# The sparse-attention mixer of the last layer as one block, with 40 attention bundles in place of 64 windows

**Profiler page.** How to read it: one execution, slowest core, us unless ns; L and a number is a source line. 1 busy time by engine, 2 the same in 40 slices (tenths; PEclk the granted TensorE clock), 3 DMA queues, 4 the chain that set the end, 5 groups by cost and what they waited for, 6 DMA issues and landing times. The chain is left out here.

```text
span 2527.3 us, 30968 instructions
## 1 busy us (share of the span) xinstructions
PE 2334.6 (92%) x13050; PEld 1771.6 (70%) x13050; DVE 1008.6 (40%) x1727; ACT 739.4 (29%) x1241; POOL 152.9 (6%) x189
## 2 busy tenths in 40 slices
PE   6999999889999999983989999999987998999997
PEld 3545555868888778883777888878764556788885
DVE  2022366343333337556134423423336653442433
ACT  2123211232222224314133423322114552431331
POOL 0004100000000000011000000000013440000000
PEclk8999999799999999986589999999987999999999
DMA  7140014012132113000022222212210004122210
GB/s 300 67 191 34 1 68 155 28 76 86 74 117 100 51 67 129 38 34 1 15 99 88 100 92 85 90 70 100 73 29 1 1 2 166 67 100 100 100 67 34
DMA packets 17114, 195.88 MB, mean 78 GB/s; under 512 B 2000, under 2 KB 3152, under 8 KB 5072
## 3 DMA queue, kind: packets, MB, share of 16 engines
q1 hardware_dynamic: 15824, 189.67, 19.9%
q10 hardware_dynamic: 1152, 4.23, 0.4%
HBM read 189.70 MB, written 2.10 MB: 76 GB/s over the span
## 5 line engine op out<-in xcount | busy, mean ns | idle before, releaser
L1698 DVE TENSOR_TENSOR wsp_mlp<-ring,wsp_mlp 128x1024 fp32r<-128x1024 f32 x128 | 156.9, 1226 | 437.5 <-ACT wsp_mlp L1660 437.5
L1660 ACT CAST wsp_mlp<-ring 128x1024 fp32r<-128x1024 f32 x128 | 134.3, 1049 | 348.7 <-PE psum L1645 344.3
L1642 PE MATMUL psum<-hs_mlp,wsp_mlp 128*128 128x512 f32 x512 | 201.4, 393 | 8.1 <-DVE hs_mlp L1531 8.1
L1642 PE MATMUL psum<-acts_mlp,wsp_mlp 128*128 128x512 f32 x512 | 202.4, 395 | 0.0
L1644 PE MATMUL psum<-hs_mlp,wsp_mlp 128*128 128x512 f32 x512 | 201.1, 393 | 0.0
L1645 PE MATMUL psum<-hs_mlp,wsp_mlp 128*128 128x512 f32 x512 | 200.9, 392 | 0.0
L1644 PE MATMUL psum<-acts_mlp,wsp_mlp 128*128 128x512 f32 x512 | 199.2, 389 | 0.0
L1645 PE MATMUL psum<-acts_mlp,wsp_mlp 128*128 128x512 f32 x512 | 199.2, 389 | 0.0
L1698 DVE TENSOR_TENSOR wsp_ffn<-ring,wsp_ffn 128x1024 fp32r<-128x1024 f32 x66 | 80.9, 1226 | 237.3 <-ACT wsp_ffn L1660 237.3
L424 PE MATMUL psum<-hsev,wspev 128*128 128x512 f32 x672 | 157.3, 397 | 3.9 <-DVE wspev L404 3.9
L424 PEld LDWEIGHTS psum<-hsev,wspev 128*128 128x128 f32 x672 | 128.9, 192 | 31.9 <-DVE wspev L404 4.7
(11 more groups left out here) (423 smaller groups left out, 3930.3 us busy)
## 6 DMA issues: line engine op xcount, KB each, us to landing
ring<-weights SPq DMA_DIRECT2D x85, 2048.0 KB, 8.1
ring<-weights SPq DMA_DIRECT2D x3, 1024.0 KB, 4.8
xT<-xin SPq DMA_DIRECT2D x2, 1024.0 KB, 7.0
cst<-consts ACTq DMA_DIRECT2D x1, 1841.0 KB, 13.9
ring<-weights SPq DMA_DIRECT2D x1, 1280.0 KB, 5.2
mixT<-ctxin ACTq DMA_DIRECT2D x1, 1024.0 KB, 15.3
ring<-weights SPq DMA_DIRECT2D x2, 512.0 KB, 3.4
arena<-arena_low SPq DMA_DIRECT2D x8, 128.0 KB, 2.4
```

What stands on the lines that cost most here:

```text
L1642: pe.matmul(tile_bank(g, j), w_hi, src[:, 0, k0 + i, :], start=(first and i == 0), stop=False)
L1660: act.copy(wsp[:, q % 2, 0, :], raw_view(q)).then_inc(s["w_hi"], 1)
L1698: dve.tensor_tensor(wsp[:, q % 2, 1, :], raw_view(q), wsp[:, q % 2, 0, :].bitcast(F32), ALU.subtract).then_inc(s["w_lo"], 1)
```

**Timings so far.**

| | us |
|---|---|
| time, median of 3 runs | 2525.43 (2520.01 to 2526.04) |
| span of the profiled execution | 2527.3 |
| TensorE busy | 2334.6 (92%) |
| VectorE busy | 1008.6 (40%) |
| ScalarE busy | 739.4 (29%) |
| GpSimd busy | 152.9 (6%) |

**Computes.**

```python
def compress_blocks(x, pos, w1, w2):
    ...
    blk = jnp.concatenate([ch[:, i:i + n_cmp] for i in range(r)], axis=2)
    blk = blk + pos[None, None, :, None, :].astype(x.dtype)
    blk = jnp.moveaxis(blk, 3, 2).reshape(b_sz, n_cmp, g_sz, CMP_BLOCK * d)
    return jax.nn.silu(blk @ w1) @ w2

def nsa_mixer(h, w_in, cmp_pos, cmp_k_w1, cmp_k_w2, cmp_v_w1, cmp_v_w2, w_out):
    q, k_c, v_c, k_s, v_s, k_w, v_w, gl = jnp.split(h @ w_in, _split_points(sizes), axis=-1)
    gates = jax.nn.sigmoid(gl.astype(f32)).reshape(b_sz, t_len, n_g, hpg, 3)
    q_r = apply_partial_rope(q, cos, sin)
    kc_blk = compress_blocks(k_c, cmp_pos, cmp_k_w1, cmp_k_w2).astype(f32)
    vc_blk = compress_blocks(v_c, cmp_pos, cmp_v_w1, cmp_v_w2).astype(f32)
    ...
        p_c = masked_softmax(jnp.einsum('bqghd,bcgd->bghqc', qn, kc_blk), cmp_end[None, :] <= t[:, None])
        o_c = jnp.einsum('bghqc,bcgd->bqghd', p_c, vc_blk)
        ...
        p_s = masked_softmax(jnp.einsum('bqghd,bgqkd->bghqk', qr, k_sel), (kpos <= t[:, None])[:, :, None])
        p_w = masked_softmax(jnp.einsum('bqghd,bkgd->bghqk', qr, kwin), m_w)
        o = g[..., 0:1] * o_c + g[..., 1:2] * o_s + g[..., 2:3] * o_w
    return out @ w_out
```

**Patch.** The four blocks and the projection behind them become one block without barriers. The column groups are reordered so that compressed keys and values come first. Shift copies, rotation, compression and the compressed scores are put between the units of the later projection groups, and the compressed softmax beside the last group, spread over ScalarE, VectorE and GpSimd; the position vector is added to the blocks on GpSimd, and the first compression layer has the blocks as stationary operand (16 products of 256 columns for keys and 16 for values, in place of 32 and 32 of 155). The attention runs in 40 bundles, five for each pair of heads, each of 4 key blocks for 2 heads: segments (branch, query block, offset) are packed into 512 columns. The product with the compressed values is done once for each pair and head over 512 columns. The probabilities are tracked for each head by itself. The weights of the output projection are claimed in the same block, and its first splits run within the last bundles. The second compression weights are loaded to a place of their own; transposed probabilities lie in a ring slot.

```diff
-    out += [("gl", 8 * 48)] + [(f"od{i}", SLOT) for i in range(5)]
-    out += [("kw1", SLOT), ("vw1", SLOT), ("cw2", 256)]
+    out += [("gl", 8 * 48), ("od0", SLOT), ("od1", SLOT), ("kw1", SLOT), ("od2", SLOT), ("vw1", SLOT)]
+    out += [("od3", SLOT), ("od4", SLOT), ("nsa", 0)]
...
+        def projection(names, src, gate, hs, wsp, ready=None):
...
+        BUNDLES = (((0, 0, 0), (0, 2, P)), ((1, 0, 0), (1, 2, P)), ((0, 1, 0), (1, 1, 2 * P)), ((0, 3, 0),), ((1, 3, 0),))
...
+        odo = projection(["odo0", "odo1"], mixT, None, hs, wsp, lambda act, k: act.wait_ge(pv_out, k + 1))
...
+                for n in range(4):
+                    sync.wait_ge(t_out, n + 1)
+                    for half in range(2):
+                        src = kvc[64 * half:64 * half + 64, n, :]
+                        g = 2 * n + half
+                        sync.dma_start(shifted[0:64, g, :], src).then_inc(shift_set[n // 2], 16)
+                        sync.dma_start(shifted[64:P, g, 0:T - 1], src[:, 1:T]).then_inc(shift_set[n // 2], 16)
+                feed(sync)
...
+                def compress(kv):
+                    pe.wait_ge(t_out, 5)
+                    pe.wait_ge(weight_landed[cw1[kv] % RING], landed(cw1[kv]))
+                    pe.wait_ge(blk_set, 2 * kv + 2)
+                    w = ring[:, cw1[kv] % RING, :].rearrange("p (l n) -> p l n", l=16)
+                    NC = NG * NB_CMP
+                    for l in range(16):
+                        last = pe.matmul(psum[0:NC, 4 * 512 + 256 * kv:4 * 512 + 256 * kv + 256],
+                                         blk[:, BLK * kv + NC * l:BLK * kv + NC * (l + 1)], w[:, l, :],
+                                         start=(l == 0), stop=(l == 15))
+                    last.then_inc(h_done, 1)
...
+                    elif q == 16:
+                        before = {j: (lambda j: lambda: pe.wait_ge(cs_out, j + 1))(j) for j in range(4)}
+                    unit(pe, q, before)
+                    if q == 8:
+                        compress(0)
+                    if q == 9:
+                        turn(0)
+                    elif q == 10:
+                        turn(1)
+                        turn(2)
+                        compress(1)
+                    elif q >= 11:
+                        turn(q - 8)
+                    if q == 11:
+                        turn_hidden()
+                    if q == 13:
+                        second_weights()
+                    if q == 15:
+                        cmp_scores()
...
+                scores(0)
+                turn_cmp(0)
+                scores(1)
+                turn_cmp(1)
+                for b in range(NB):
+                    if b + 2 < NB:
+                        scores(b + 2)
+                    if b >= 1:
+                        values(b - 1)
+                    turn_probs(b)
+                values(NB - 1)
+                odo.on_pe(pe)
...
             @block.scalar
             def _(act):
...
+                for b in range(NB):
+                    if b % NBP == 1 and b >= NBP:
+                        store(b // NBP - 1)
+                    if b + 2 < NB:
+                        exps(b + 2, 0)
+                    out(b)
+                    if b + 2 < NB:
+                        exps(b + 2, 1)
+                    if b in (32, 36):
+                        odo.high(act, (b - 32) // 4)
+                store(7)
+                odo.on_act(act, 2)
...
             @block.vector
             def _(dve):
...
+                for b in range(NB):
+                    if b + 2 < NB:
+                        lows(b + 2)
+                    if b + 1 < NB:
+                        inverse(b + 1, 1)
+                    out(b)
+                    if b + 2 < NB:
+                        inverse(b + 2, 0)
+                    if b in (33, 37):
+                        odo.low(dve, (b - 33) // 4)
+                odo.on_dve(dve, 2)
...
             @block.gpsimd
             def _(pool):
...
+                blocks_of(0)
+                blocks_of(1)
+                for r in range(8):
+                    cosine(r)
+                mask(0)
+                cosine(8)
+                mask(1)
+                cosine(9)
+                less(0)
+                cosine(10)
+                less(1)
+                scale(0)
+                cosine(11)
+                scale(1)
...
-        n1.close()
-        project(["odo0", "odo1"], mixT, None)
```

More of the change, by code:

```diff
@@ L10 @@
 import math
+from collections import namedtuple
 from contextlib import ExitStack
@@ L359, in program, with split_products @@
         f_at = dict.fromkeys(f_names, 0)
-        def split_products(names, src, hs, wsp, tokens=(), gain=None, flip=0):
+        def split_products(names, src, hs, wsp, tokens=(), gain=None, flip=0, between=None, ready=None):
             s, b0 = f_sems, dict(f_at)
@@ L368, in split_products @@
             for g, name in enumerate(names):
+                if between is not None:
+                    between(g)
                 raw.append(claim(name))
@@ L405, in low, with unit @@
                                   ALU.subtract).then_inc(s["w_lo"], 1)
[L407 removed]
+            def unit(pe, q, before={}):
                 g, u = q // 4, q % 4
@@ L413, in unit @@
                     out = bank(4 * ((g + flip) % 2) + j)
-                    if j == 3 and before_last is not None:
-                        before_last()
+                    if j in before:
+                        before[j]()
                     for i in range(2):
@@ L1423, in _ @@
                 def _(pe):
[L1424 to L1435, removed]
+                    steps.on_pe(pe)
                 @block.scalar
                 def _(act):
[L1439 to L1445, removed]
+                    steps.on_act(act)
                 @block.vector
                 def _(dve):
[L1449 to L1461, removed]
+                    steps.on_dve(dve)
                 @block.sync
@@ new lines, in program, with segments, stat2 @@
+        cs_max, cs_sum, cs_inv, cs_gain = (past[:, 574 + 64 * i:638 + 64 * i] for i in range(4))
+        pairs2 = [(t, j) for t in range(2) for j in range(4)]
+        BUNDLES = (((0, 0, 0), (0, 2, P)), ((1, 0, 0), (1, 2, P)), ((0, 1, 0), (1, 1, 2 * P)), ((0, 3, 0),), ((1, 3, 0),))
+        NBP = len(BUNDLES)
+        NB = NBP * len(pairs2)
+        st2 = past[:, 830:830 + 12 * NB]
+        later = inv_h
+        def segments(b):
+            return BUNDLES[b % NBP]
+        def stat2(b, kind, par, seg=0, n=1):
+            at = 12 * b + 4 * kind + 2 * par + seg
+            return st2[:, at:at + n]
@@ new lines, in program @@
+        shift_set = [sem(f"shift_set{kv}") for kv in range(2)]
+        blk_set, h_done, comp_out, hid_turn, hid_out, w2_done, w2_out = (
+            sem(n) for n in ("blk_set", "h_done", "comp_out", "hid_turn", "hid_out", "w2_done", "w2_out"))
+        cs_done, cs_out, cs_mask, cs_peak, cs_sub, cs_exp, cs_total, cs_prob, cs_turn, pc_out = (
+            sem(n) for n in ("cs_done", "cs_out", "cs_mask", "cs_peak", "cs_sub", "cs_exp", "cs_total", "cs_prob", "cs_turn",
+                             "pc_out"))
@@ L2446, in program, with claim_cw1 @@
         used(gl_done, 1)
+        cw1 = []
+        def claim_cw1(g):
+            if g >= 2 and g < 4:
+                cw1.append(claim("kv"[g - 2] + "w1"))
+                used(h_done, g - 1)
         high, low, unit, group_done = split_products([f"od{g}" for g in range(5)], xT, hs, wsp, tokens=(4,),
-                                                     gain=lambda k: V("mix1", k, 1), flip=flip)
+                                                     gain=lambda k: V("mix1", k, 1), flip=flip, between=claim_cw1)
@@ new lines, in program @@
+        odo = projection(["odo0", "odo1"], mixT, None, hs, wsp, lambda act, k: act.wait_ge(pv_out, k + 1))
+        dests = [(kvc[:, n, :], 1.0) for n in range(4)] + [(qT[:, n, :], 0.125) for n in range(8)]
+        dests += [(kr[:, n, :], -1.0) for n in range(4)] + [(vtok[:, n, :], 1.0) for n in range(4)]
+        turn_bank_of = (5, 5, 6, 7, 0, 1, 2, 3, 4, 5, 6, 7)
+        ROPED = len(turn_bank_of)
+        unroped = [qT[:, n, :] for n in range(8)] + [kr[:, n, :] for n in range(4)]
+        roped = [qr[:, n, :] for n in range(8)] + [kr[:, n, :] for n in range(4)]
@@ new lines, in turn_hidden, with second_weights @@
+                def turn_hidden():
+                    NC = NG * NB_CMP
+                    pe.wait_ge(comp_out, 2)
+                    pe.wait_ge(r_out, 3)
+                    for a in range(4):
+                        last = pe.transpose(psum[:, 6 * 512 + a * NC:6 * 512 + (a + 1) * NC],
+                                            comp[0:NC, a * P:(a + 1) * P], ident[0:NC, 0:NC])
+                    last.then_inc(hid_turn, 1)
+                def second_weights():
+                    w2 = cw2.rearrange("p (v m n) -> p v m n", v=2, m=2)
+                    pe.wait_ge(cw2_landed, 16)
```

(149 more changed lines are left out.)

532 lines of the change are left out of this document (203 added, 329 removed).

**Effect.** New time over old: 0.9699, so faster.

The changed kernel takes 2447.97 us (2447.0 to 2449.83, 4 runs) against 2524.16 us on the same chip: ratio 0.9699, 95% interval 0.9676 to 0.9721. The span of the profiled execution is 2446.9 us. The forecast was 2433 us. The profiled executions differ by 80.4 us, the medians by 76.2.

What follows compares the result with a forecast made beforehand. TensorE was taken to bound the mixer while it projects, with barriers and chains costing time behind that. Gains of 51, 32 and 9 us sum to 92, taking 2525 to 2433 us, range 2408 to 2470.

Steps and rivals of the forecast that it cites:

- 51 in the stages ahead of the attention: Projection, rotation, compression and compressed softmax before the attention: 220 us becomes 169, a gain of 51 us.
- 32 in the attention: Attention: 64 windows taking 164 us become 40 bundles taking 132 us, a gain of 32 us.
- 9 at the output projection: Output projection: its 10 us wait for weights goes nearly whole, with weights fetched and first splits made during the attention.
- the 220 us of before: Stages ahead of the attention in the kernel before, taken from 1704 to 1924 us, the base for the gain of 51.
- 120 for the projection: Mixer's projection, kept by the change: 120 us, where it took 124 with TensorE busy 120.
- 30 for rotation and compression: Rotation and compression, run between projection units with products cut from 64 to 32: about 30 us for the 44 before.
- 12 for the compressed softmax: Compressed softmax stage, moved between projection units: 12 us at full clock for TensorE's 24 us at half clock.
- 7 for fresh waits: Ahead of the attention: 7 us, where the last group waits for compressed-score copies and where the pipeline fills.
- The step that failed: Ahead of the attention: rotation, compression and compressed-softmax work all runs between the projection's units at full clock.
- 3.3 us for a bundle: Attention: scores 1.1, value records 1.0, transposes 1.0 and compressed values 0.2 us per bundle, 132 us for 40.
- The rival: In-order VectorE and GpSimd queues stall projection units, bundles take 5 us: about 2531 us; chance of slower 0.03.

**Why the prediction was right in direction and 15 us too low.**

The kernel went from 2524.2 to 2448.0 us, ratio 0.9699 (0.9676 to 0.9721). The forecast was 2433 us with a range of 2408 to 2470: a gain of 92 us, made of 51 in the stages ahead of the attention, 32 in the attention and 9 at the output projection. The two traces give 37.0, 29.3 and 12.4 (10.8 for the wait and 1.6 behind it), 78.6 in all.

**The main cause.** The four blocks left TensorE waiting at their borders and inside the softmax and attention chains, and one of their stages ran its products at about half rate. Undone one at a time in the changed kernel, four parts cost the mixer 11.0, 19.3, 11.4 and 10.4 us, 52 of the 78.6 if they add up, which was not tried:

- The compression's products fell from 35.2 us to 14.1, because GpSimd now lays the blocks side by side. With the weights made stationary again the 64 products took 14.6 us and the mixer no longer than with the change; with the moving operand read once more with a step of 16 elements they took 27.5 us and the mixer 11.0 us more. The other 7.7 of the 35.2 us are about what 31 more columns in each old product come to (an estimate).
- The packing of 64 windows into 40 bundles: with the windows put back, all else kept, the mixer took 19.3 us more.
- The compressed softmax beside the last projection group: put behind it, 11.4 us more in the trace, while the median time grew by 5.8, within the spread of its runs.
- The output projection in the same block, with its weights in place before the attention starts: put back into its own block with a late fetch, 10.4 us more; with the barrier but the early fetch, 5.9.

The rest was not undone one by one. It holds the 7.7 us of columns, the 10.0 us of TensorE waits that the trace of before has ahead of the compression, 3.1 at the barrier and 6.9 for the shift copies, and that the trace of after does not have, and the 5 us by which an attention of 64 windows inside the one block (164.1 us) beats that of before (169.1). The wait at the barrier, in the trace of before:

```profile
1829.84 5.13 PE L2560 MATMUL psum<-arena_low,cst 128*128 128x512 f32 x8 [3.08 <-PEq L2450]
```

**The stages ahead of the attention, 51 forecast, 37.0 measured: TensorE's work was mis-sized.** Of the 14 us that are missing, half are a slip of the cut: the 220 us of before were taken at round numbers, 2.3 us ahead of the first product of the projection and 4.9 past the first transposes of the attention, and between the two there were only 212.9 to gain from. The other half is work. The forecast allowed 162 us of it (120 for the projection, 30 for rotation and compression, 12 for the compressed softmax) and 7 for fresh waits. Measured were 169.0 us of TensorE busy (161.3 up to the end of the projection and its last rotation, and 7.7 in the filling, the first scores and transposes ahead of the attention's first bundle) and 6.9 of waits. The step that failed is that all of it would run at full clock once it stood between the projection's units. The compressed scores are narrow products of 31 columns. TensorE did not pause in them, yet the granted clock, 1.00 when they began at 1829.2 us, was 0.57 behind 1834, and the next unit of the projection (24 products, second row) took 7.1 us where six units in a row take 5.5 each:

```profile
1834.00:1838.15 4.15, 4.15 (x46) 4.09 (x45) 0.00 (x0) 0.05 (x1) 1.78 (x2) 0.57 0.00 0
1838.15:1845.21 7.06, 7.06 (x26) 5.71 (x25) 1.83 (x2) 1.99 (x3) 0.00 (x0) 0.77 0.00 0
```

The scores took 9.0 us. Put behind the projection they took 13.6 at a clock of 0.50, the lower of the two levels (1.2 of 2.4 GHz), so at the full clock they would take 6.8. The fall thus cost about 3.8 us, 2.2 in the scores and 1.6 in the unit behind (an estimate from these figures). The filling ran at 0.76 on average and lost about 2 us in the same way: eight score records took 2.08 us there and 1.14 later. Another 2.7 us are the narrow products for the gates, 10.2 us at a clock of 0.68 in this execution and 7.5 at 0.95 in that of before; in the changed kernel with stationary weights in the compression they took 7.4, so that is chance and not the change. These three come to about 8.5 us, a little more than the 7 that are to be explained.

The waits came out as sized, but not where they were expected: the last group never waited for copies of the compressed scores, and the filling waits 4.7 us for VectorE and 1.9 for GpSimd (timeline of after):

```profile
1864.65 1.12 PE L2565 MATMUL psum<-arena_low,cst 128*128 128x512 f32 x2 [0.24 <-DVE arena_low L2884]
1870.48 2.08 PE L2681 MATMUL psum<-arena_low 64*128 64x128 f32 x8 [4.71 <-DVE arena_low L2887]
```

The first scores need two banks that VectorE must empty (L2887), and its in-order queue is full with the second half of the softmax and the last rotation until then (VectorE, then GpSimd, same microseconds):

```profile
1860.17 1.80 DVE L2850 TENSOR_TENSOR cst<-cst 128x32 f32<-128x32 f32 x1
...
1864.51 1.18 DVE L2848 TENSOR_REDUCE cst<-hT 128x32 f32<-128x992 f32 x1
1865.72 0.18 DVE L2849 TENSOR_SCALAR cst<-cst 128x32 f32<-128x32 f32 x1
1865.94 1.06 DVE L2850 TENSOR_TENSOR cst<-cst 128x32 f32<-128x32 f32 x1
...
1868.93 1.40 DVE L2887 TENSOR_SCALAR arena_low<-psum,arena_low 128x512 f32<-128x512 f32 x2
```

```profile
1860.06 1.87 POOL L2975 TENSOR_TENSOR hT<-hT,cst 128x992 f32<-128x992 f32 x1
...
1865.86 1.09 POOL L2957 TENSOR_TENSOR arena_low<-arena_low,cst 128x512 f32<-128x512 f32 x1 [1.25 <-PE psum L2565]
```

That the queue order is the cause of the wait is read from the trace; it was not tried with another order.

**A wrong reason with a right number.** The forecast took the compression from 44 to 30 us with its rotations because the products fell from 64 to 32. The number of products is not what counts: 64 products of 124 columns cost 14.6 us, 32 of 256 cost 14.1. The step of the moving operand does, and with it the extra columns.

**The attention, 32 forecast, 29.3 measured.** The attention took 139.9 us where 132 were forecast. The gain came out closer than that only because the attention of before, cut at its first transposes, took 169.1 us and not the 164 of the forecast: luck. The estimate of 3.3 us for a bundle from the durations of one window was close: two equal bundles follow each other in 3.11 us, bound by TensorE. Averaged over the attention it is 3.5, since each pair of heads adds 1.0 us for its compressed values and about 0.8 us of waiting until ScalarE has stored the pair before (5.7 us in 7 waits). That wait was not in the sum. TensorE's total of waits is small in either form; the gain over 64 windows is 8.8 us of waits and 15.5 of TensorE busy time (145.6 against 130.1).

**The output projection, 9 forecast, 12.4 measured.** The wait of 10.8 us went whole, for the weights were there before the attention began and not fetched during it as forecast: beside the attention the DMA moved 2 GB/s. The rival, in-order queues that stall the projection's units and stretch each bundle to 5 us, did not come: beside the projection VectorE held TensorE up by 0.2 us, in front of the attention by 4.7.

**What to carry to other kernels.**

Look at the access pattern of a matmul's moving operand before counting products: laying a stepped operand side by side on an idle engine nearly halved its products' time here (27.5 to 14.6 us). When stages that wait on chains are slid beside a stage bound by TensorE, add up TensorE's own work, ask at which clock each narrow part of it will run, and then, apart, size the filling of the next pipeline, with all that an in-order engine must first work off. Packing uneven windows to equal bundles pays even when the arithmetic stays the same: fewer, longer groups mean fewer waits and less time listed as busy.

**What the runs showed of the hardware.**

A float32 matmul of 124 columns took 0.43 us with a moving operand read in steps of 16 elements (64 bytes), 0.23 us with the same columns side by side. The Trainium skill, Advanced Engine Details and Errata, SBUF Cachelines, says that an access which goes to another line of 16 bytes each time pays a penalty, without its size. The trace agrees, with 27.5 against 14.6 us for 64 products; no step but this one was tried.

A VectorE addition of 32 elements took 1.80 us (1860.17 to 1861.97) while GpSimd's instruction on 992 elements ran, and ended 0.04 us after it; the next time it took 1.06 us beside a GpSimd instruction of 1.09. The Trainium skill, SBUF — State Buffer, Who interferes with whom, says that a VectorE instruction with two inputs in SBUF contends with a GpSimd instruction that reads SBUF, and that the contention is an exclusive lock; these two rows agree.

A stretch without a pause did not keep the clock up: in 64 float32 products of 31 columns TensorE was listed as busy throughout, and the granted clock was 1.00 from 1829.2 to 1834.0 us and 0.57 from there to 1838.15. With the same products behind the projection, after a wait of 4.7 us, it was 0.50 over all 13.6 us.
